# The dense products of a two-layer decoder step on one core: one plain fp32 product in place of three rounded ones

## The chip, the cores and the metric

The kernel is one program for one core of one Trainium2 chip. The metric is device microseconds of one execution. Three executions of the kernel before took 2755.71, 2757.65 and 2760.05 us, a median of 2757.65 us. TensorE (PE in the rows) multiplies, VectorE (DVE) and ScalarE (ACT) do elementwise work, GpSimd (POOL) casts and masks, SyncE (SP) issues the transfers.

## The reference, cut to what matters

The reference is one inference step of a decoder trunk of two layers for 1024 prompt tokens and 32 sample tokens (8 sequences of 4), all in fp32. In outline, per layer:

```
h   = rmsnorm(x) * (1 + sc1) + sh1
p   = h @ w_in + b_in                      # 1024 -> about 2700 columns
ha  = mLSTM over chunks of 128 tokens      # heads of 48 and 96
hb  = causal pooling in windows 2, 4, 8, 16, then a 64x64 product per group
hc  = attention with forget gates, prompt and paged cache
x   = x + g1 * (concat(ha, hb, hc) @ w_out)          # 1024 x 1024
h2  = rmsnorm(x) * (1 + sc2) + sh2
x   = x + g2 * (square(relu(h2 @ w_up)) @ w_down)    # 1024 -> 4096 -> 1024
```

The shifts, scales and gates (sh, sc, g) come from a product of the condition rows with `w_ada`. The products with `w_in`, `w_out`, `w_up` and `w_down` are called dense here; all tokens, 1056 columns, pass through them.

## The kernel before, in words

Activations lie feature-major in SBUF: a tile of 128 features by 1056 tokens per row group, 8 such tiles for a width of 1024. A dense weight matrix is cut into panels of 1024 x 128 values (512 KB). A panel produces 128 output features for all tokens. It is multiplied in 3 parts of 352 tokens, each part over 8 tiles k of the contraction, into one PSUM bank per part. There are 21 panels of `w_in` per layer, 8 of `w_out` and 64 of the MLP (`w_ff` holds the up and the down panels), 186 in all.

Each product of a weight tile w and an activation tile a, both fp32, is made as three products of rounded values (type fp32r): high weights times high activations, high weights times low activations, low weights times high activations. `part_product` (L303) issues the three, and `third` in the projection (L855) has its own copy of that loop:

```
for w, a in ((wh, high), (wh, low), (wl, high)):
    last = nc.tensor.matmul(PS[:, 3 * p + part, 0:CW], w[:, k, :], a[:, k, part * CW:(part + 1) * CW], ...)
```

The halves are made beside it. `stream` (L277) gives the four functions of a weight stream. `load` (SP) brings panel n to one of two `raw` buffers, after the panel that lay there has been split. `split_high` (POOL, L295) casts it into `whi`. `split_low` (DVE, L300) subtracts to get `wlo`. PE waits for the count `split`. The homes are two pairs `whi`, `wlo`; the late six panels of `w_out` and of the last MLP group have six pairs of their own (`ohi`/`olo`, `dhi`/`dlo`). For activations, ACT writes the high half (`aH`, `hH`) and DVE the low half (`aL`, `hL`): `modulate` and `lower_half` (L236, L245) for the first norm, `high` and `low` in `phase_norm` (L580) for the later ones, three DVE operations per up panel in the MLP (L2434 and the two after it), and `mix_high` and `mix_low` (L2145, L2346) with copies on ACT (L2308) for the mixed heads before `w_out`.

The program is a row of blocks, each of them ended by all engines together: a start block (condition rows of the first layer, squares, past sums), and per layer a projection, an attention and an output-and-MLP block. In the projection the panels are multiplied one third at a time and the small products of the mLSTM, the pooling and the condition rows lie between the thirds in an order that is written out. The attention block has no dense products; all its products are of plain fp32 values, bar a few in bf16 and fp32r. In the MLP, `panel` (L311) and `panel_by_tile` (L325) follow each other, with 16 small matmuls of a condition row after the first third of some panels. `by_phases` (L2183) multiplies the 8 panels of `w_out`, and the last 8 of the MLP, first for two thirds of the tokens and then for the last third, so that the norm of the first tokens is made beside the products of the last.

Small products of plain fp32 values are there already. One of them has the very shape of a dense product: `pool_product` (L875, matmul at L882) multiplies a 128 x 128 block-diagonal weight with a 128 x 1056 fp32 tile in parts of 352 columns:

```
for n in range(NCH):
    last = nc.tensor.matmul(PS[:, 3 + n, 0:CW], par[:, PARAM["wpool"]][:, j * P:(j + 1) * P],
                            ubar[j][:, n * CW:(n + 1) * CW], start=True, stop=True)
```

It is called for j = 0 and 1 in each of the two layers, with NCH = 3 parts: 12 matmul calls in all.

Of the kernel before, what the change touches and what calls it, by code (L numbers as in the profile page):

```python
# [59 lines left out]
def trunk(nc, xT, cT, consts, suffix, params, g_final, w_first, first_params, w_ada, next_params, w_in, w_out, w_ff, state, hist, kv, lfT, pages,  # L60
# [35 lines left out]
    hH = tile("hH", [P, KT, TOK], F0 + 2 * KT * ROW, F32R)  # L96
    hL = tile("hL", [P, KT, TOK], F0 + KT * ROW, F32R)
# [3 lines left out]
    ohi = [tile(f"ohi{i}", [P, KT, P], aH0 + 8192 * i, F32R) for i in range(6)]  # L101
    olo = [tile(f"olo{i}", [P, KT, P], aH0 + 8192 * i + 4096, F32R) for i in range(6)]
    dhi = [tile(f"dhi{i}", [P, KT, P], F0 + 24 * ROW - 49152 + 8192 * i, F32R) for i in range(6)]
    dlo = [tile(f"dlo{i}", [P, KT, P], F0 + 24 * ROW - 49152 + 8192 * i + 4096, F32R) for i in range(6)]
# [62 lines left out]
    HALVES = ("chain", "few", "scaled", "modded", "high", "low")  # L167
# [68 lines left out]
    def modulate(act, N, sc, sh, tiles=range(KT)):  # L236

        for k in tiles:
            t = plain[k % 4]
            act.wait_ge(N["scaled"], k + 1)  # L240
            nc.scalar.activation(t[:], t[:], ACT.Identity, scale=mod[:, sc + k, 0:1], bias=mod[:, sh + k, 0:1]).then_inc(N["modded"], 1)
            act.wait_ge(N["modded"], k + 1)
            nc.scalar.activation(aH[:, k, 0:SEQ], t[:], ACT.Copy).then_inc(N["high"], 1)

    def lower_half(dve, N, k):  # L245

        dve.wait_ge(N["high"], k + 1)
        nc.vector.tensor_tensor(aL[:, k, 0:SEQ], plain[k % 4][:], aH[:, k, 0:SEQ].bitcast(F32), ALU.subtract).then_inc(N["low"], 1)

    def scale_tile(dve, N, k):  # L250

        if k >= 4:
            dve.wait_ge(N["low"], k - 3)
        nc.vector.tensor_tensor(two(plain[k % 4][:]), two(x[:, k, 0:SEQ]), PS[:, 6:8, :], ALU.mult).then_inc(N["scaled"], 1)

    def scale_rows(dve, N, sc, sh):
# [3 lines left out]
        def sample_columns():  # L260
# [5 lines left out]
            link(nc.vector.tensor_tensor(f4, f4, token(sh), ALU.add))  # L266
            link(nc.vector.tensor_copy(aH[:, :, SEQ:TOK], few[:]))
            nc.vector.tensor_tensor(aL[:, :, SEQ:TOK], few[:], aH[:, :, SEQ:TOK].bitcast(F32), ALU.subtract).then_inc(N["few"], 1)
        scale_tile(dve, N, SCALED_EARLY)
        sample_columns()  # L270
        lower_half(dve, N, 1)
        for k in range(SCALED_EARLY + 1, KT):
            scale_tile(dve, N, k)
            lower_half(dve, N, k - 1)
        lower_half(dve, N, KT - 1)

    def stream(name, source, spot=lambda n: n % 2, home=lambda n: (whi[n % 2], wlo[n % 2]), freed=lambda n: NCH * (n - 1) if n >= 2 else 0, landed_before=0):  # L277

        loaded = [sem(f"{name}_loaded{i}") for i in range(2)]
        s = {n: sem(f"{name}_{n}") for n in ("high", "split", "done", "room", "used")}  # L280

        def landed(n):
            return 16 * sum(spot(i) == spot(n) for i in range(landed_before, n + 1))
# [19 lines left out]
    def part_product(p, part, k, high, low, home=None):  # L303
# [7 lines left out]
    def panel(pe, s, n, high, low, beside=None, after=None):  # L311

        pe.wait_ge(s["split"], n + 1)
        for part in range(NCH):
            if n >= 2:
                pe.wait_ge(s["room"], NCH * (n - 2) + part + 1)
            for k in range(KT):
                last = part_product(n % 2, part, k, high, low)
# [6 lines left out]
    def panel_by_tile(pe, s, n, high, low, tile_ready, beside=None, after=None):  # L325

        pe.wait_ge(s["split"], n + 1)
        if n >= 2:
            pe.wait_ge(s["room"], NCH * (n - 1))
        for k in range(KT):  # L330
            tile_ready(k)
            for part in range(NCH):
                last = part_product(n % 2, part, k, high, low)
# [6 lines left out]
    def panel_pair(pe, s, N, high, low):  # L340

        for k in range(KT):
            pe.wait_ge(N["low"], k + 1)
            if k == 0:
                for p in range(2):
                    pe.wait_ge(s["split"], p + 1)
                    for part in range(NCH - 1):
                        part_product(p, part, k, high, low)
                pe.wait_ge(N["few"], 1)
            for p in range(2):  # L350
                for part in range(NCH - 1 if k == 0 else 0, NCH):
                    last = part_product(p, part, k, high, low)
# [23 lines left out]
    i_norm.update(norm("norm1", ROOTS + ("scaled", "modded", "high", "low")))  # L376
    SCALED_EARLY = 2
    i_par = sem("in_parameters")
    i_w, first_load, first_high, first_low = stream("in", lambda n: w_in[n:n + 1])
# [4 lines left out]
    with nc.Block() as block:  # L384
# [51 lines left out]
        def _(pool):  # L436
# [7 lines left out]
            for n in range(2):  # L444
                first_high(pool, n)
# [66 lines left out]
        def _(dve):  # L512
# [38 lines left out]
            first_low(dve, 0)  # L551
            lower_half(dve, i_norm, 0)
            dve.wait_ge(i_norm["low"], 1)
            dve.wait_ge(a_moved, BLOCKS)
            dve.wait_ge(a_padded, 3)
            dve.wait_ge(i_w["split"], 1)
# [23 lines left out]
    def phase_norm(S, N, first, dest, sc, sh):  # L580

        dh, dl = dest
# [33 lines left out]
        def scale(dve, ph, k):  # L616
# [4 lines left out]
            if k >= free:  # L621
                dve.wait_ge(N["low"], i - free + 1)
# [3 lines left out]
        def high(act, ph, k):  # L626
            act.wait_ge(N["scaled"], KT * (first + ph) + k + 1)
            nc.scalar.activation(dh[:, k, prompt(ph)], buffer(ph, k)[:, 0:tokens(ph)], ACT.Identity, bias=mod[:, sh + k, 0:1]).then_inc(N["high"], 1)

        def low(dve, ph, k):  # L630
            dve.wait_ge(N["high"], KT * (first + ph) + k + 1)
            r = prompt(ph)
            nc.vector.scalar_tensor_tensor(dl[:, k, r], buffer(ph, k)[:, 0:tokens(ph)], mod[:, sh + k, 0:1], dh[:, k, r].bitcast(F32),
                                           ALU.add, ALU.subtract).then_inc(N["low"], 1)

        def samples(dve, link):
# [6 lines left out]
            link(nc.vector.tensor_tensor(f4, f4, token(sh), ALU.add))  # L643
# [1978 lines left out]
```

## Time and profile before

| what | value |
|---|---|
| median of three executions | 2757.65 us |
| profiled execution | 2763.0 us |
| its span (first to last instruction) | 2761.3 us |
| PE busy | 2688.6 us, 97% |
| DVE busy | 1233.8 us, 45% |
| ACT busy | 639.5 us, 23% |
| POOL busy | 263.3 us, 10% |
| granted TensorE clock, mean | 0.992 |
| mean DMA rate | 107 GB/s |

A matmul's record lasts from its issue until its end is modelled, so records of following matmuls overlap, and the mean duration in a group is longer than the distance from one start to the next. Busy time of an engine is the union of its records. The distance between starts (the pitch) is what a long run of matmuls costs; it is read from how long a merged run of records lasts and how many records it has. The granted clock is a share of 2.4 GHz; 0.5 is the lower level, 1.2 GHz.

### The profile page before, as it was taken

The page shows a single profiled execution, that of the slowest core. Times are in us where ns is not written, and L with a number is a line of the kernel's source. Part 1 is how long each engine was busy: PE and PEld are TensorE (multiplying, and loading weights), DVE is VectorE, ACT ScalarE, POOL GpSimd, SP SyncE. Part 2 cuts the span into 40 slices and gives each one's busy share as a digit, 9 for nine tenths or more (in the row PEclk, how much of TensorE's full clock was granted, in tenths as well). Part 3 has the DMA queues.
Part 4 walks back from the last instruction along what each step waited for, and adds up shares of the span by engine and source line. Part 5 has one row for each costly group of instructions (what it writes and reads, how often), then busy time and mean ns, then how long its engine had stood idle before and what let it go on. Part 6 is the DMA issues. An engine that isn't in the chain of part 4 may idle for free. (4 is left out here: it accounts for less than half of the span.)

```text
span 2761.3 us, 48567 instructions
## 1 busy us (share of the span) xinstructions
PE 2688.6 (97%) x20596; PEld 2504.3 (91%) x20596; DVE 1233.8 (45%) x2223; ACT 639.5 (23%) x1058; POOL 263.3 (10%) x330
## 2 busy tenths in 40 slices
PE   6999999999999999999999999999999999999998
PEld 4999976699999999999999999667999999999998
DVE  5725535647423423324357354455653242242344
ACT  4324334423111101000132432443220000000012
POOL 0100100020000000000111011001000000000010
PEclk9999989999999999999999999899999999999999
DMA  8541178731222221111134102896112111111111
GB/s 308 160 102 39 62 256 313 252 117 46 90 79 92 77 92 59 57 47 46 62 113 120 52 32 103 319 331 216 47 54 77 46 47 46 47 54 46 47 60 65
DMA packets 107449, 295.37 MB, mean 107 GB/s; under 512 B 19669, under 2 KB 32854, under 8 KB 105442
## 3 DMA queue, kind: packets, MB, share of 16 engines
q1 hardware_dynamic: 107074, 291.49, 31.0%
q8 instruction: 163, 2.67, 0.4%
q0 software_dynamic: 160, 0.79, 0.1%
q14 instruction: 52, 0.43, 0.0%
HBM read 269.61 MB, written 22.63 MB: 106 GB/s over the span
## 5 line engine op out<-in xcount | busy, mean ns | idle before, releaser
L307 PE MATMUL PS<-hH,whi 128*128 128x352 f32 x1632 | 531.9, 326 | 4.8 <-PEq L1604 2.9
L307 PE MATMUL PS<-hL,whi 128*128 128x352 f32 x1632 | 523.2, 321 | 0.0
L307 PE MATMUL PS<-hH,wlo 128*128 128x352 f32 x1632 | 522.8, 320 | 0.0
L307 PE MATMUL PS<-aH,whi 128*128 128x352 f32 x1344 | 438.6, 326 | 3.7 <-PEq L384 3.2
L307 PE MATMUL PS<-aL,whi 128*128 128x352 f32 x1344 | 431.5, 321 | 0.0
L307 PE MATMUL PS<-aH,wlo 128*128 128x352 f32 x1344 | 431.3, 321 | 0.0
L295 POOL CAST whi<-raw 128x1024 fp32r<-128x1024 f32 x158 | 167.3, 1059 | 1660.9 <-PE PS L307 1328.3
L307 PEld LDWEIGHTS PS<-hH,whi 128*128 128x128 f32 x1632 | 306.2, 188 | 12.3 <-issue 7.2
L307 PEld LDWEIGHTS PS<-hL,whi 128*128 128x128 f32 x1632 | 306.7, 188 | 0.0
L307 PEld LDWEIGHTS PS<-hH,wlo 128*128 128x128 f32 x1632 | 305.9, 187 | 0.0
L861 PE MATMUL PS<-aH,whi 128*128 128x352 f32 x912 | 303.5, 333 | 1.9 <-ACT F L1071 1.9
L861 PE MATMUL PS<-aH,wlo 128*128 128x352 f32 x912 | 293.6, 322 | 0.0
L861 PE MATMUL PS<-aL,whi 128*128 128x352 f32 x912 | 293.2, 322 | 0.0
L307 PEld LDWEIGHTS PS<-aH,whi 128*128 128x128 f32 x1344 | 252.8, 188 | 9.0 <-issue 4.5
L307 PEld LDWEIGHTS PS<-aL,whi 128*128 128x128 f32 x1344 | 253.3, 188 | 0.0
L307 PEld LDWEIGHTS PS<-aH,wlo 128*128 128x128 f32 x1344 | 252.5, 188 | 0.0
L300 DVE TENSOR_TENSOR wlo<-raw,whi 128x1024 fp32r<-128x1024 f32 x160 | 195.1, 1219 | 120.7 <-POOL whi L295 119.2
L2434 DVE TENSOR_TENSOR aH<-ev 128x1056 fp32r<-128x1056 f32 x64 | 83.9, 1311 | 272.3 <-ACT ev L2320 272.3
L2320 ACT ACTIVATE ev<-PS 128x1056 f32<-128x1056 f32 x64 | 67.5, 1055 | 573.3 <-PE PS L307 573.3
L861 PEld LDWEIGHTS PS<-aH,whi 128*128 128x128 f32 x912 | 171.7, 188 | 10.5 <-issue 4.2
L861 PEld LDWEIGHTS PS<-aL,whi 128*128 128x128 f32 x912 | 172.1, 189 | 0.4
L861 PEld LDWEIGHTS PS<-aH,wlo 128*128 128x128 f32 x912 | 171.9, 189 | 0.0
(370 smaller groups left out, 3568.8 us busy)
## 6 DMA issues: line engine op xcount, KB each, us to landing
KVp<-kv SPq DMA_DIRECT2D x256, 384.0 KB, 5.4
raw<-w_ff SPq DMA_DIRECT2D x128, 512.0 KB, 3.5
raw<-w_in SPq DMA_DIRECT2D x42, 512.0 KB, 3.5
wad_single<-w_ada SPq DMA_DIRECT2D x40, 512.0 KB, 3.5
wad<-w_ada SPq DMA_DIRECT2D x32, 512.0 KB, 5.3
x_spill<-x SPq DMA_DIRECT2D x2, 4224.0 KB, 12.9
wada<-w_first SPq DMA_DIRECT2D x8, 1024.0 KB, 7.6
raw<-w_out SPq DMA_DIRECT2D x16, 512.0 KB, 3.5
```

The lines of the kernel that those rows point to most:

```text
L295: nc.gpsimd.tensor_copy(home(n)[0][:], raw[spot(n)][:]).then_inc(s["high"], 1)
L300: nc.vector.tensor_tensor(wl[:], raw[spot(n)][:], wh[:].bitcast(F32), ALU.subtract).then_inc(s["split"], 1)
L307: last = nc.tensor.matmul(PS[:, 3 * p + part, 0:CW], w[:, k, :], a[:, k, part * CW:(part + 1) * CW], start=k == 0 and w is wh and a is hig ...
L861: last = nc.tensor.matmul(PS[:, part, 0:CW], w[:, k, :], a[:, k, part * CW:(part + 1) * CW], start=k == 0 and w is whi[n % 2] and a is aH, ...
L2320: nc.scalar.activation(three(ev[n % 2][:]), banks(n % 2), ACT.Relu).then_inc(s["room"], NCH)
L2434: link(nc.vector.tensor_tensor(aH[:, j, :], t, t, ALU.mult))
```

## The change

Each dense product is one matmul of the fp32 weights as they come from memory and of the fp32 activations. The tiles `aL`, `hL`, `whi`, `wlo` and the six pairs go. `load` writes a panel into a ring of four buffers (or the six single homes, and `raw` for the first two panels of `w_out`) once the panel four back has been multiplied; PE waits for the transfer itself (`arrived`). No cast and no subtraction of a weight panel is left. ACT or DVE writes the activation once. The product with `w_out` reads the mixed heads where they lie in `F`. The counts `high`, `low` and `split` go, and what waited for them waits for `modded`, for `done` or for the transfer. The list of panels, their order, the parts of 352 columns and all other products stay.

```
-    aH = tile("aH", [P, KT, TOK], aH0, F32R)
-    aL = tile("aL", [P, KT, TOK], aL0, F32R)
+    aH = tile("aH", [P, KT, TOK], aH0)
-    whi = [tile(f"whi{s}", [P, KT, P], W0 + 4096 * (2 + s), F32R) for s in range(2)]
-    wlo = [tile(f"wlo{s}", [P, KT, P], W0 + 4096 * (4 + s), F32R) for s in range(2)]
+    ring = [tile(f"ring{s}", [P, KT, P], W0 + 4096 * (2 + s)) for s in range(4)]
...
-            nc.scalar.activation(t[:], t[:], ACT.Identity, scale=mod[:, sc + k, 0:1], bias=mod[:, sh + k, 0:1]).then_inc(N["modded"], 1)
-            act.wait_ge(N["modded"], k + 1)
-            nc.scalar.activation(aH[:, k, 0:SEQ], t[:], ACT.Copy).then_inc(N["high"], 1)
-
-    def lower_half(dve, N, k):
-
-        dve.wait_ge(N["high"], k + 1)
-        nc.vector.tensor_tensor(aL[:, k, 0:SEQ], plain[k % 4][:], aH[:, k, 0:SEQ].bitcast(F32), ALU.subtract).then_inc(N["low"], 1)
+            nc.scalar.activation(aH[:, k, 0:SEQ], t[:], ACT.Identity, scale=mod[:, sc + k, 0:1], bias=mod[:, sh + k, 0:1]).then_inc(N["modded"], 1)
...
         def load(sp, n):
-            before = max((m for m in range(n) if spot(m) == spot(n)), default=-1)
-            if before >= 0:
-                sp.wait_ge(s["split"], before + 1)
-            sp.dma_start(raw[spot(n)][:], source(n).rearrange("a p k n -> (a p) k n")).then_inc(loaded[spot(n)], 16)
-
-        def split_high(pool, n):
-            pool.wait_ge(loaded[spot(n)], landed(n))
+            if landed(n) > 16:
+                sp.wait_ge(loaded[n % 4], landed(n) - 16)
             if freed(n):
-                pool.wait_ge(s["done"], freed(n))
-            nc.gpsimd.tensor_copy(home(n)[0][:], raw[spot(n)][:]).then_inc(s["high"], 1)
-
-        def split_low(dve, n):
-            wh, wl = home(n)
-            dve.wait_ge(s["high"], n + 1)
-            nc.vector.tensor_tensor(wl[:], raw[spot(n)][:], wh[:].bitcast(F32), ALU.subtract).then_inc(s["split"], 1)
-        return s, load, split_high, split_low
+                sp.wait_ge(s["done"], freed(n))
+            sp.dma_start(home(n)[:], source(n).rearrange("a p k n -> (a p) k n")).then_inc(loaded[n % 4], 16)
+
+        def arrived(eng, n):
+            eng.wait_ge(loaded[n % 4], landed(n))
+        return s, load, arrived
...
-        wh, wl = home or (whi[p], wlo[p])
-        for w, a in ((wh, high), (wh, low), (wl, high)):
-            last = nc.tensor.matmul(PS[:, 3 * p + part, 0:CW], w[:, k, :], a[:, k, part * CW:(part + 1) * CW],
-                                    start=k == 0 and w is wh and a is high, stop=k == KT - 1 and w is wl)
-        return last
+        w = home or ring[n % 4]
+        return nc.tensor.matmul(PS[:, 3 * (n % 2) + part, 0:CW], w[:, k, :], a[:, k, part * CW:(part + 1) * CW],
+                                start=k == 0, stop=k == KT - 1)
...
                     for k in range(KT):
-                        for w, a in ((whi[n % 2], aH), (whi[n % 2], aL), (wlo[n % 2], aH)):
-                            last = nc.tensor.matmul(PS[:, part, 0:CW], w[:, k, :], a[:, k, part * CW:(part + 1) * CW],
-                                                    start=k == 0 and w is whi[n % 2] and a is aH, stop=k == KT - 1 and w is wlo[n % 2])
+                        last = nc.tensor.matmul(PS[:, part, 0:CW], ring[n % 4][:, k, :], aH[:, k, part * CW:(part + 1) * CW],
+                                                start=k == 0, stop=k == KT - 1)
...
-            if n < KT + 2:
-                return 2 * KT + n - KT + 1
-            if n < KT + 4:
-                return third_done(n - 2)
             if n < NP - KT + 2:
-                return NCH * (n - 1)
+                return third_done(n - 4)
...
-                by_phases(0, (hH, hL), lambda part, k: pe.wait_ge(mixed, KT * part + k + 1))
+                by_phases(0, F[:, OA:OA + KT, :], None)
...
-                        link(nc.vector.tensor_tensor(aH[:, j, :], t, t, ALU.mult))
-                        link(nc.vector.tensor_tensor(t, t, t, ALU.mult))
-                        nc.vector.tensor_tensor(aL[:, j, :], t, aH[:, j, :].bitcast(F32), ALU.subtract).then_inc(s["used"], 1)
+                        nc.vector.tensor_tensor(aH[:, j, :], t, t, ALU.mult).then_inc(s["used"], 1)
```

## Rows read from the trace of the kernel before

**Rows 1.** The page, part 1: engine, busy us, share of the span, instructions.

```profile
PE 2688.6 (97%) x20596; PEld 2504.3 (91%) x20596; DVE 1233.8 (45%) x2223; ACT 639.5 (23%) x1058; POOL 263.3 (10%) x330
```

**Rows 2.** Waits of PE: engine, line, released by, us in total, times, longest.

```profile
PE PS L474 <- DMA wada<-w_first: 22.5, 4, 6.7
PE PS L1744 <- DMA KVp<-kv: 10.8, 9, 3.0
...
PE PS L307 <- PEq L384: 3.2, 1, 3.2
PE PS L307 <- PEq L1604: 2.9, 2, 1.4
...
PE PS L307 <- DVE olo L300: 1.9, 2, 0.9
...
PE PS L307 <- issue: 1.3, 2, 0.7
```

**Rows 3.** Chain that ended last: start us, us, what, records.

```profile
2128.79 591.57 PE PS L307 x3720
...
2755.96 2.95 DVE out_rows L2385 x6
```

**Rows 4.** Groups by form on PE: shapes, records, busy us, mean ns, idle before.

```profile
L307 PE MATMUL PS<-hH,whi 128*128 128x352 f32 x1632 | 531.9, 326 | 4.8 <-PEq L1604 2.9 <-issue 1.3 <-DVE wlo L300 0.2
...
L307 PE MATMUL PS<-aH,whi 128*128 128x352 f32 x1344 | 438.6, 326 | 3.7 <-PEq L384 3.2 <-DVE aL L268 0.4
...
L861 PE MATMUL PS<-aH,whi 128*128 128x352 f32 x912 | 303.5, 333 | 1.9 <-ACT F L1071 1.9
...
L307 PE MATMUL PS<-hH,ohi 128*128 128x352 f32 x288 | 93.3, 324 | 2.0 <-DVE olo L300 1.9
L307 PE MATMUL PS<-aH,dhi 128*128 128x352 f32 x288 | 93.1, 323 | 0.1
```

**Rows 5.** Line L882, the pooling product: records, duration ns min/median/max, starts, shapes.

```profile
L882 PEld LDWEIGHTS PS<-ubar,par x24: 186/190/192, 156.3 to 1529.3; 128*128 128x128 f32 x24
L882 PE MATMUL PS<-ubar,par x24: 457/459/563, 156.3 to 1529.6; 128*128 128x352 f32 x24
```

**Rows 6.** Timeline of PE at the two pooling products of layer 0: start us, us.

```profile
156.34 2.04 PE L882 MATMUL PS<-ubar,par 128*128 128x352 f32 x6
...
171.96 1.94 PE L882 MATMUL PS<-ubar,par 128*128 128x352 f32 x6
```

**Rows 7.** Timeline of PE at a condition row within an MLP panel.

```profile
1002.51 0.62 PE L2164 MATMUL PS<-wad_single,cs 128*9 128x128 f32 x16
1003.06 0.43 PE L307 MATMUL PS<-aH,whi 128*128 128x352 f32 x1
1003.33 0.32 PE L307 MATMUL PS<-aL,whi 128*128 128x352 f32 x1
```

**Rows 8.** Windows, 401 to 551: us, busy by engine (PE PEld DVE ACT POOL), clock, DMA.

```profile
401.00:551.00 150.00, 142.33 (x1894) 94.53 (x1886) 87.33 (x245) 63.06 (x147) 5.27 (x18) 1.00 0.82 292
```

**Rows 9.** The page, part 5: the casts and subtractions of weight panels.

```profile
L295 POOL CAST whi<-raw 128x1024 fp32r<-128x1024 f32 x158 | 167.3, 1059 | 1660.9 <-PE PS L307 1328.3
...
L300 DVE TENSOR_TENSOR wlo<-raw,whi 128x1024 fp32r<-128x1024 f32 x160 | 195.1, 1219 | 120.7 <-POOL whi L295 119.2
```

**Rows 10.** The page, part 6: panel transfers, count, KB each, us to landing.

```profile
raw<-w_ff SPq DMA_DIRECT2D x128, 512.0 KB, 3.5
raw<-w_in SPq DMA_DIRECT2D x42, 512.0 KB, 3.5
...
raw<-w_out SPq DMA_DIRECT2D x16, 512.0 KB, 3.5
```

**Rows 11.** Timeline at the end of the start block.

```profile
52.15 0.18 DVE L532 TENSOR_TENSOR mod<-PS,nxt 128x18 f32<-128x18 f32 x1 [0.68 <-PE PS L485]
...
53.38 1.22 DVE L248 TENSOR_TENSOR aL<-plain,aH 128x1024 fp32r<-128x1024 f32 x1
...
55.28 0.63 PE L307 MATMUL PS<-aH,whi 128*128 128x352 f32 x1 [3.17 <-PEq L384]
```

More of the change, by code:

```diff
@@ L166, in trunk @@
     ROOTS = ("summed", "rooted", "inverted", "spread")
-    HALVES = ("chain", "few", "scaled", "modded", "high", "low")
+    HALVES = ("chain", "few", "scaled", "modded")
     def norm(name, parts):
@@ L270, in scale_rows, with stream @@
         sample_columns()
-        lower_half(dve, N, 1)
         for k in range(SCALED_EARLY + 1, KT):
             scale_tile(dve, N, k)
[L274 to L280, printed above, removed]
+    def stream(name, source, home=lambda n: ring[n % 4], freed=lambda n: 5 if n == 4 else NCH * (n - 3) if n > 4 else 0, landed_before=0):
+        loaded = [sem(f"{name}_loaded{i}") for i in range(4)]
+        s = {n: sem(f"{name}_{n}") for n in ("done", "room", "used")}
@@ L311, in panel, with part_product @@
-    def panel(pe, s, n, high, low, beside=None, after=None):
-        pe.wait_ge(s["split"], n + 1)
+            if landed(n) > 16:
+                sp.wait_ge(loaded[n % 4], landed(n) - 16)
+            if freed(n):
+                sp.wait_ge(s["done"], freed(n))
[3 more added lines that the diff above has]
+        return s, load, arrived
+    def part_product(n, part, k, a, home=None):
+        w = home or ring[n % 4]
+        return nc.tensor.matmul(PS[:, 3 * (n % 2) + part, 0:CW], w[:, k, :], a[:, k, part * CW:(part + 1) * CW],
+                                start=k == 0, stop=k == KT - 1)
@@ L314, in panel @@
+    def panel(pe, s, arrived, n, a, beside=None, after=None):
+        arrived(pe, n)
         for part in range(NCH):
@@ L317, in panel @@
             for k in range(KT):
-                last = part_product(n % 2, part, k, high, low)
+                last = part_product(n, part, k, a)
             last.then_inc(s["done"], 1)
@@ L323, in panel, with panel_by_tile @@
             after(n)
-    def panel_by_tile(pe, s, n, high, low, tile_ready, beside=None, after=None):
-        pe.wait_ge(s["split"], n + 1)
+    def panel_by_tile(pe, s, arrived, n, a, tile_ready, beside=None, after=None):
+        arrived(pe, n)
         if n >= 2:
@@ L332, in panel_by_tile @@
             for part in range(NCH):
-                last = part_product(n % 2, part, k, high, low)
+                last = part_product(n, part, k, a)
             if k == 2 and beside:
@@ L351, in panel_pair @@
                 for part in range(NCH - 1 if k == 0 else 0, NCH):
-                    last = part_product(p, part, k, high, low)
+                    last = part_product(p, part, k, a)
                 if k == KT - 1:
@@ L627, in high @@
             act.wait_ge(N["scaled"], KT * (first + ph) + k + 1)
[L628 to L634, printed above, removed]
+            nc.scalar.activation(dh[:, k, prompt(ph)], buffer(ph, k)[:, 0:tokens(ph)], ACT.Identity, bias=mod[:, sh + k, 0:1]).then_inc(N["modded"], 1)
         def samples(dve, link):
@@ L751, in _ @@
                     if n == 2:
-                        sp.wait_ge(N["low"], KT)
+                        sp.wait_ge(N["modded"], KT)
+                        sp.wait_ge(N["few"], 1)
                     for g in loads_at.get(n, ()):
@@ L1015, in _ @@
                 if begun:
-                    pe.wait_ge(s["split"], 2)
                     sums(pe, 1)
@@ L1024, in _ @@
                                 if part == NCH - 1 and n == 0:
-                                    pe.wait_ge(N["low"], k + 1)
-                                last = part_product(n, part, k, aH, aL)
+                                    pe.wait_ge(N["modded"], k + 1)
+                                last = part_product(n, part, k, aH)
                                 if part == 0 and k == 5:
@@ L2129, in _ @@
                             sp.dma_start(nxt[:], next_params[l]).then_inc(nxt_loaded, 16)
-                    if n == KT:
-                        sp.wait_ge(s["split"], KT)
                     for i in ada_of(n):
-                        if i > 2 * KT:
+                        if i == 2 * KT:
+                            sp.wait_ge(s["done"], 2 * KT + 2)
+                        else:
                             sp.wait_ge(ada_rows, extra + i)
                         sp.dma_start(wad_single[:], w_ada[l * CONDS + i]).then_inc(ada_single, 16)
+                if not last_layer:
+                    for n in range(NP, AHEAD):
+                        arrived(sp, n)
                 if last_layer:
@@ L2172, in fold_rows, with third @@
                         nc.tensor.matmul(PS[:, 7, 0:9], mrow[:, 0:P], c("fold"), start=True, stop=True).then_inc(ada_folded, 1)
-                def third(n, part, operands, tile_ready=None, half=None):
+                def third(n, part, operand, tile_ready=None, half=None):
                     for k in range(KT):
@@ L2304, in by_phases @@
                         square_part(run, ph, KT - 1)
-                for part in range(2):
-                    for k in range(0 if part else MIXED_EARLY, KT):
-                        nc.scalar.activation(hH[:, k, cut(part)], F[:, MIX[k], cut(part)], ACT.Copy).then_inc(high, 1)
                 nc.scalar.activation(SA["spare"][:], c("eps"), ACT.Sqrt)
@@ L2389, in by_phases @@
                 def by_phases(run):
-                    _, _, _, invert, scale, _, low, _ = (mid, end)[run]
+                    _, _, _, invert, scale, _, _ = (mid, end)[run]
                     final = run and last_layer
@@ L2397, in by_phases @@
                                 invert(dve, 0)
-                            if ph and not final:
-                                for k in tiles_beside.get(j - 1, ()):
-                                    low(dve, 0, k)
                             for k in beside:
```

206 lines of the change are left out of this document (52 added, 154 removed).

## The prediction

> **What bounds the kernel now.** I read the shares of busy time first: PE is busy 97% of the span, DVE 45%, ACT 23%, POOL 10% [rows 1]. The reader is to see that only TensorE has no slack. Second, the waits of PE [rows 2]: the two longest, 22.5 us for the first condition weights and 10.8 us for keys and values, stand in the start block and in the attention, where no dense product is; the waits in front of dense products are 3.2, 2.9, 1.9 and 1.3 us. Third, the chain that ended last [rows 3]: it holds one unbroken piece of 591.57 us with 3720 dense matmuls, and the tail behind the last product is a few short DVE pieces. So the time is the number of matmuls times their pitch, and the work that splits weights and activations lies almost wholly beside it.
>
> **Dense products before.** The pitch of a rounded matmul of 352 columns is 591.57 / 3720 = 0.1590 us [rows 3]. A product is three of them, 0.4771 us. How many products there are is the count of the first of each three, by form: 1632 + 1344 + 912 + 288 + 288 = 4464 [rows 4]. A check from the transfers: 128 + 42 + 16 = 186 panels [rows 10], each of 8 tiles by 3 parts, again 4464. They fill 4464 x 0.4771 = 2130 us.
>
> **A plain product.** The trace of before has plain fp32 matmuls of exactly this form, 128x128 weights and 128x352 moving values, in the pooling product. Its code makes 12 calls; the trace has 24 matmuls and 24 weight loads for them [rows 5]. So a plain product is two matmuls on the engine, each with its own weight load. The median record lasts 459 ns, where the rounded ones that wait for nothing last 323 on average [rows 5, 4]: longer by 136 ns, nearly the 146.7 ns that 352 columns take at 2.4 GHz. Each of the two thus streams the columns twice. The pitch: six records at 171.96 last 1.94 us together, the last of them 0.459, so five pitches are 1.48 us and one is 0.296 us [rows 6]; 2 x 352 columns at 2.4 GHz are 0.2933. I take 0.2955 us (the printed times are rounded to 10 ns, so five pitches leave 2 ns of doubt), hence 0.591 us for a product against 0.477.
>
> The weight loads last 186 to 192 ns there [rows 5], less than the pitch of 295, so they stay hidden. That the pooling product's weights are the same for three parts changes nothing in it, since it loads them again each time.
>
> Bounds for this term: from below 0.5867 us a product (the columns alone, four times 146.7 ns), +489 us in all. From above, the six records at 156.34, which come behind small matmuls of another shape: 2.04 - 0.46 = 1.58 us, 0.316 a record [rows 6], 0.632 a product, +692 us in all. I take the row at 171.96, because it follows dense matmuls directly, as nearly every product of the new kernel does. The term: 4464 x (0.5910 - 0.4771) = 4464 x 0.1139 = **+508.6 us**.
>
> **The passage from small matmuls to dense ones.** After the 16 small matmuls of a condition row the first dense matmul and the next stand 0.27 us apart instead of 0.16 [rows 7]. The pooling product at 156.34, which follows such small ones, lasts 2.04 instead of 1.94 us [rows 6]. It is the same 0.1 us with a rounded and with a plain follower, so it belongs to the change of shape and not to the type: it stays, cost 0.
>
> **The splits of the weight panels.** 158 casts on POOL of 1.06 us and 160 subtractions on DVE of 1.22 us go [rows 9], with those of the six-pair homes. PE had waited for them only 1.9 us, twice before the third panel of `w_out` [rows 2]. That goes: -1.9 us. The rest was hidden under a panel of matmuls, 72 x 0.159 = 11.4 us, and is worth nothing.
>
> **The splits of the activations.** At the start the first product waits for the block's end, which waits for `aL`: DVE is done with it at 54.60 and the product starts 0.68 us later [rows 11]. Without this cast and subtraction, and without the first panel's, DVE's last work is the addition that ends at 52.33. The first product then starts at about 53.0: -2.3 us. Before `w_out` ACT, DVE and POOL no longer make halves; the wait at the block's beginning (2.9 us in two layers [rows 2]) is mostly the common end of the attention block, and one subtraction fewer in front of it may save a few tenths. The 1.3 us of "issue" before the first MLP panel depend on a DVE queue that loses its subtractions; I count them as gone, -1.3 us. In the MLP the three DVE operations per up panel become one. They stood beside 11.4 us of matmuls: 0. Sum of the stalls that go: -1.9 - 2.3 - 1.3 = -5.5, with the few tenths **-6 us**. Bounds: 0, and all four waits in front of dense products, 3.2 + 2.9 + 1.9 + 1.3 = -9.3 us.
>
> **The new waits.** PE now waits for the transfer of a panel, SP for the multiplication of the panel four back. Queued behind SP's wait are the loads of the next panels, the condition weights and, in the projection, the outputs and the state. A panel lands 3.5 us after its issue [rows 10] and lasts 24 x 0.591 = 14.2 us on PE. In the MLP SP also waits for the condition row of the panel before it, which holds a load back until about one and two thirds of a panel ahead of its use, 24 us for 3.5. Cost 0; if this cover failed, each late panel would cost up to 3.5 us, and PE waits for everything behind it. The six late panels of `w_out` are all issued at the block's beginning beside the reload of x. The first of them is due after 32 products, 19 us. Also 0. The ACT and DVE work per panel gets 14.2 us where it had 11.4, so no wait for a PSUM bank comes in.
>
> **The rest.** The attention, the start's condition rows and the tail keep every instruction but two small subtractions. Cost 0, with 3 us either way.
>
> **A rule of the skill beside this.** The Trainium skill, "FP8 and Floating Point Precision", TensorE Precision Notes, says that true FP32 takes four passes through the array. That agrees with two records of two column streams each. Its page "TensorE: Matmul & The Clock Gate", Back-to-back issue gap, gives N/2.4 + 2.5 ns a matmul when warm, 149 ns for 352 columns. As an estimate from that page, with four passes priced as four matmuls, a product takes 597 ns, a growth of 535 us and 3287 us in the end. The row has 2.5 ns at most twice a product, not four times, and the same page's gap is 10 ns below the 159 ns that the rounded matmuls show here.
>
> **The sum.** The profiled execution took 2763.0 us with a span of 2761.3, so 1.7 lies around it. 2763.0 + 508.6 - 6 = 3265.6 us. That execution was 5.3 us above the median of the runs shown (2757.65); on the median, 2757.65 + 502.6 = **3260 us**.
>
> **Rivals.**
>
> *A plain product costs one half, not two.* This is the mechanism that would make the kernel faster: if the second record of a product were not there for weights that come straight from memory, a product would take 0.2955 us, and 4464 of them 1319 us, 811 less than before: 2757.65 - 811 - 6 = 1941 us. It decides from 0.478 us a product down (0.4771 + 6/4464), which is 1.62 of the measured halves. For it speaks only that the two records of one call are nowhere named as one product; against it the plain count of 24 records for 12 calls. The Trainium skill, "Perfetto Trace Analysis", Engine Utilization, halves the array's output rate for FP32_LOW_HIGH, which read as a rule for a whole product gives this case; read as a rule for each of two records it gives mine. The trace speaks for the second. Chance 3%, and the same place holds the case that the matmuls aren't made as plain ones at all.
>
> *The clock falls.* A product that keeps the array busy in another pattern could lose the granted clock. Each microsecond at the lower level does half the work of one at 2.4 GHz, so if a tenth of the 2638 us of dense work fell to it, 264 us would be added: 3524; for one hundredth 26 us, 3286. Against it: 150 us of the attention, nearly all plain fp32 products, at a granted 1.00 with PE busy 142 us [rows 8]. Chance 3%.
>
> *The passage price at every product.* If a plain product with new weights each time always paid the 0.1 us of the row at 156.34, 446 us would come on top, 3706 us; if once per part of 8 products, 56 us, 3316 us. Against it: the six at 171.96 don't pay it, although each loads weights. Chance 3%.
>
> *More is freed than the waits show.* All waits in front of dense products go, the pitch is at the columns' own 0.5867, and the attention runs 5 us shorter: 2757.65 + 489 - 9 - 5 = 3233 us. For it: DVE loses 195 us of panel subtractions [rows 9]. Against it: where PE is 100% busy there is nothing to free. Chance 4%.
>
> **How the numbers follow.** The forecast has 87%: 3260 us, from 3237 (the lower pitch, 489 - 9) to 3287 (a pitch of 0.594 and 12 us in waits that the first use of a ring may bring). The fourth rival touches the low end. I set the range at 3236 to 3290; outside lie the other three rivals and the edges, below 20% together. What a measurement of this kernel can tell from no change is 0.2%, 5.5 us. Faster by more: 0.03, from the first rival. Within: 0.01. Slower: 0.96.
>
> **What would show it.** In the trace after: 8928 dense matmul records in place of 13392, in pairs at the form 128x352, of about 460 ns, with a pitch of 0.2955 us (a piece of the chain of N of them lasts 0.2955 N; a panel 14.2 us). PE's busy share at 97 to 98%. No cast at POOL on a panel. The start's dense product at about 53 us. The attention blocks within 3 us of their lengths before. The prediction is wrong if 4464 dense records appear, if the pitch leaves 0.293 to 0.298, if the granted clock in the MLP is under 1.00, or if PE waits for a ring transfer.

## The result and the profile after

The kernel after takes 3261.27 us (median of three, 3260.69 to 3261.54), against 2757.65 before: a ratio of 1.1825, 95% interval 1.1798 to 1.1852. The forecast was 3260 us. On another chip, five executions of it beside nine of the kernel before gave medians of 3259.92 and 2761.55 us, a ratio of 1.1799 (1.1783 to 1.1815).

The first lines are the page of the kernel after, part 1 (engine, busy us, share, instructions), which answers to [rows 1].

```profile
span 3259.0 us, 38943 instructions
...
PE 3192.2 (98%) x16132; PEld 2059.1 (63%) x16132; DVE 777.7 (24%) x1797; ACT 617.8 (19%) x1022; POOL 46.9 (1%) x124
```

DVE lost 456 us of work and POOL 216 us, and the time went up by 18%: PE was the bound before and is it now. Next the groups by form on PE of the kernel after, which answer to [rows 4] (shapes, records, busy us, mean ns, idle before).

```profile
L282 PE MATMUL PS<-hH,ring 128*128 128x352 f32 x3072 | 922.1, 461 | 1.6 <-issue 1.3
L282 PE MATMUL PS<-aH,ring 128*128 128x352 f32 x2688 | 808.7, 461 | 1.0 <-PEq L358 1.0
L807 PE MATMUL PS<-aH,ring 128*128 128x352 f32 x1824 | 560.8, 463 | 0.9 <-ACT F L1016 0.8
L282 PE MATMUL PS<-F,outs 128*128 128x352 f32 x576 | 171.3, 459 | 0.1
L282 PE MATMUL PS<-aH,downs 128*128 128x352 f32 x576 | 171.3, 459 | 0.1
L282 PE MATMUL PS<-F,raw 128*128 128x352 f32 x192 | 58.1, 461 | 1.7 <-PEq L1533 1.7
```

The records add up to 3072 + 2688 + 1824 + 576 + 576 + 192 = 8928, twice 4464: each product is two matmuls, as in the pooling product, and they last as long (459 to 463 ns on average, against a median of 459 there [rows 5]). The chain that ended last has the same unbroken piece of the last MLP as [rows 3] (start us, us, what, records), now with two records where it had three:

```profile
2478.43 733.77 PE PS L282 x2480
...
3253.68 2.95 DVE out_rows L2269 x6
```

733.77 / 2480 = 0.29588 us a record, 0.5918 a product. For the same 1240 products the piece of before took 591.57 us, so this piece alone grew by 142.2. Over all: 4464 x (0.5918 - 0.4771) = +512 us.

The waits of PE in the kernel after that answer to [rows 2] (us in total, times, longest; PEq is PE's own sequencer, here at the start of a block):

```profile
PE PS L446 <- DMA wada<-w_first: 22.0, 4, 6.9
PE PS L1665 <- DMA KVp<-kv: 12.6, 11, 3.1
...
PE PS L282 <- PEq L1533: 1.7, 2, 0.9
...
PE PS L282 <- issue: 1.3, 2, 0.7
PE PS L282 <- PEq L358: 1.0, 1, 1.0
```

The wait for `olo` is gone, that at the end of the start block fell from 3.2 to 1.0, that at the end of the attention from 2.9 to 1.7. The "issue" of 1.3 us is still there. No wait for a panel's transfer is among the waits of this profile.

By stretch, from the starts of the first and last dense matmul around each attention in the two profiled executions (spans 2761.3 and 3259.0), with the products of the stretch times 0.1147 us:

| stretch | before, us | after, us | difference | from the pitch | rest |
|---|---|---|---|---|---|
| start, to the first dense matmul | 55.3 | 50.8 | -4.5 | 0 | -4.5 |
| projection 0 (504 products) | 317.9 | 371.4 | +53.6 | +57.8 | -4.2 |
| attention 0 | 180.3 | 178.4 | -1.8 | 0 | -1.8 |
| w_out, MLP 0, projection 1 (2232) | 1174.7 | 1429.6 | +254.9 | +256.0 | -1.1 |
| attention 1 | 179.1 | 178.8 | -0.3 | 0 | -0.3 |
| w_out, MLP 1 (1728) | 841.9 | 1038.1 | +196.2 | +198.2 | -2.0 |
| tail | 12.1 | 11.7 | -0.4 | 0 | -0.4 |

The differences add up to 497.7 us, the growth of the span: 512.0 from the pitch, less 14.3. The profiled execution of before was 5.3 us above its median, so on the medians the growth is 503.6.

### The profile page after: what moved, and what is told of

It is laid out like the page before. It is cut to its first block and busy times, and to the rows that moved or that the text cites. A ratio compares the mean times of both kernels' runs of the same rounds, so it can differ in the third digit from the quotient of the medians.

```text
span 3259.0 us, 38943 instructions
## 1 busy us (share of the span) xinstructions
PE 3192.2 (98%) x16132; PEld 2059.1 (63%) x16132; DVE 777.7 (24%) x1797; ACT 617.8 (19%) x1022; POOL 46.9 (1%) x124
## 5 line engine op out<-in xcount | busy, mean ns | idle before, releaser
L282 PE MATMUL PS<-hH,ring 128*128 128x352 f32 x3072 | 922.1, 461 | 1.6 <-issue 1.3
L282 PE MATMUL PS<-aH,ring 128*128 128x352 f32 x2688 | 808.7, 461 | 1.0 <-PEq L358 1.0
L282 PEld LDWEIGHTS PS<-hH,ring 128*128 128x128 f32 x3072 | 579.6, 190 | 322.7 <-issue 7.2
L282 PEld LDWEIGHTS PS<-aH,ring 128*128 128x128 f32 x2688 | 508.3, 190 | 282.2 <-issue 6.9
L807 PE MATMUL PS<-aH,ring 128*128 128x352 f32 x1824 | 560.8, 463 | 0.9 <-ACT F L1016 0.8
L807 PEld LDWEIGHTS PS<-aH,ring 128*128 128x128 f32 x1824 | 341.1, 190 | 186.4 <-issue 3.7
L2298 DVE TENSOR_TENSOR aH<-ev 128x1056 f32<-128x1056 f32 x64 | 80.5, 1258 | 535.4 <-ACT ev L2211 535.4
L282 PE MATMUL PS<-F,outs 128*128 128x352 f32 x576 | 171.3, 459 | 0.1
L282 PE MATMUL PS<-aH,downs 128*128 128x352 f32 x576 | 171.3, 459 | 0.1
L282 PEld LDWEIGHTS PS<-F,outs 128*128 128x128 f32 x576 | 109.3, 190 | 61.2 <-PE PS L573 0.7
L282 PEld LDWEIGHTS PS<-aH,downs 128*128 128x128 f32 x576 | 109.3, 190 | 61.2 <-PE PS L573 0.7
L1937 ACT ACTIVATE Trow<-Trow,lowest 128x128 f32<-128x128 f32 (+7 forms) x96 | 73.9, 770 | 94.8 <-DVE lowest L1798 94.8
## 6 DMA issues: line engine op xcount, KB each, us to landing
ring<-w_ff SPq DMA_DIRECT2D x116, 512.0 KB, 3.6
ring<-w_in SPq DMA_DIRECT2D x42, 512.0 KB, 3.7
wad_single<-w_ada SPq DMA_DIRECT2D x40, 512.0 KB, 3.6
wad<-w_ada SPq DMA_DIRECT2D x32, 512.0 KB, 5.2
x_spill<-x SPq DMA_DIRECT2D x2, 4224.0 KB, 13.6
outs<-w_out SPq DMA_DIRECT2D x12, 512.0 KB, 9.9
```

The lines of the kernel that those rows point to most:

```text
L282: return nc.tensor.matmul(PS[:, 3 * (n % 2) + part, 0:CW], w[:, k, :], a[:, k, part * CW:(part + 1) * CW], start=k == 0, stop=k == KT - 1)
L807: last = nc.tensor.matmul(PS[:, part, 0:CW], ring[n % 4][:, k, :], aH[:, k, part * CW:(part + 1) * CW], start=k == 0, stop=k == KT - 1)
L1937: nc.scalar.activation(Trow[i % 2][e][:, 0:n], Trow[i % 2][e][:, 0:n], ACT.Exp, scale=-1.0, bias=lowest[:, i % 4, e:e + 1], accum_out=sums ...
L2298: nc.vector.tensor_tensor(aH[:, j, :], t, t, ALU.mult).then_inc(s["used"], 1)
```

## The experiments

Each stands with its edit against the kernel that it starts from. The times of e2, e3, e4 and e7 are single executions.

**Plain products with all splitting kept (e1, and e9 on the chip of the second timing).**

```
-        for w, a in ((wh, high), (wh, low), (wl, high)):
-            last = nc.tensor.matmul(..., w[:, k, :], a[:, k, ...], ...)
+        return nc.tensor.matmul(..., wh[:, k, :].bitcast(F32), high[:, k, ...].bitcast(F32), start=k == 0, stop=k == KT - 1)
```

> The kernel before with all its splitting kept, but one plain fp32 matmul of the high halves in place of the three rounded ones; the low halves are made and not used, so the result leaves them out. Theory (the time is the pitch of the plain product and the splits lie beside it): a product of 0.5917 us as in the kernel after, 4464 x (0.5917 - 0.4771) = +511.6 us, and of the 8 us that the kernel after gained in waits none: 2757.65 + 511.6 = 3269 us, 7 to 9 above the kernel after. Rival (the splits disturb PE when they run beside it, so the kernel after gained more by their going): over 3280 us. Second rival (the splits are hidden completely and the gain at the start is by the clock's phase): 3261 to 3264.

Measured: 3267.57 us (four executions, 3265.38 to 3271.32), ratio to the before of its chip (2763.89) 1.1829; 3269 was expected. The chips differ by some us, so the gain of the splits' going needed both kernels on one chip:

> The kernel after, on the same chip as the next two, so that they can be compared without a difference of chips. Expected 503 us above the kernel before of the same chip, give or take 3.

> The kernel of e1 once more (all splitting kept, one plain matmul a product), beside the kernel after on one chip. Theory (the splits lie beside PE, and their going is worth the few waits in front of dense products): 4 to 9 us above the kernel after; the first profile's span was 4.6 above. Rival (they are worth nothing at all): within 2 us.

Measured on one chip, five executions each: 3259.92 (kernel after) and 3268.76 (splits kept), 8.8 us apart, with intervals of the ratio to before that don't overlap (1.1783 to 1.1815 and 1.1819 to 1.1852). The kernel after stands 498.4 us above the before of this chip, below the 500 to 506 that I expected. The matmul itself makes all of the growth: e9 stands 507.2 us above before, and the last MLP's piece in e1 has the pitch of the kernel after:

```profile
2482.76 733.77 PE PS L306 x2480
```

The going of the splits takes back 8.8 us of it, 2% of the change. In e9's profile the waits in front of dense products stand as before, except the one for `olo`:

```profile
PE PS L306 <- PEq L382: 3.2, 1, 3.2
PE PS L306 <- PEq L1601: 2.9, 2, 1.4
...
PE PS L858 <- ACT F L1068: 1.9, 1, 1.9
...
PE PS L306 <- issue: 1.3, 2, 0.7
```

`olo` is made there as in the kernel before, yet PE no longer waits for it: the slower products ahead of it cover the same subtraction. The slower product alone thus earns that part of my 6 us, whatever becomes of the splits.

The profiles say where the rest lies. From the start of the first to that of the last dense product of the last stretch (w_out and MLP 1), the kernel after, e1 and e9 all take 1038.1 us: there the splits are worth nothing. The two profiled executions of this chip differ by 9.3 us: 1.2 before the first dense product, 2.8 in projection 0, 2.4 in attention 0, 3.5 in the middle stretch. In e9 three waits are longer by 4.4 us in all (3.2 against 1.0, 2.9 against 1.7, 1.9 against 0.9). Most of the rest are short falls of the granted clock among dense products, which e9 has in this execution and the kernel after has not. Windows of before, behind its wait of 1.9 us for ACT (columns: PE busy, PEld, DVE, ACT, POOL, granted clock, DMA):

```profile
83.90:87.30 3.40, 3.40 (x13) 3.40 (x12) 0.00 (x0) 0.61 (x1) 3.21 (x5) 0.50 0.51 165
87.30:90.70 3.40, 3.40 (x23) 3.40 (x23) 1.23 (x1) 3.35 (x4) 1.80 (x6) 1.00 0.00 0
```

The same of e9, behind the same wait:

```profile
88.30:91.70 3.40, 3.40 (x7) 2.03 (x6) 0.00 (x0) 0.93 (x1) 3.21 (x6) 0.50 0.51 154
91.70:95.10 3.40, 3.40 (x13) 2.12 (x12) 1.23 (x1) 3.35 (x4) 1.48 (x4) 1.00 0.02 5
```

The first line of each is at the lower level, the second at full clock. About half as many matmuls pass at the lower level, so one such fall costs some 1.7 us, an estimate from these lines. e9's profile has three among dense products (at 88.3, 610.5 and 2020.2), e1's has none with the same kernel. So the falls vary from one execution to the next. Whether the splits make them more frequent stays open, and so does what makes up about half of the 8.8 us.

**Plain products over half the columns (e4).** Against the kernel after:

```
+        c0 = (k % 2) * (CW // 2)
-        return nc.tensor.matmul(PS[..., 0:CW], w[:, k, :], a[:, k, part * CW:(part + 1) * CW], ...)
+        return nc.tensor.matmul(PS[..., c0:c0 + CW // 2], w[:, k, :], a[:, k, part * CW + c0:part * CW + c0 + CW // 2], ...)
```

> The kernel after with each plain matmul over 176 columns in place of 352 (even tiles the first, odd tiles the second half of a part; half of each contraction is left out). Theory (each of the two matmuls of a product streams its columns twice at 2.4 GHz, and its weight load is hidden): a pitch of 2 x 176 / 2.4 + 2.5 = 149 ns, 4464 x (0.5917 - 0.298) = 1311 us less, 1950 us. Rival (the 159 ns of the rounded matmuls is what a weight load of this kind costs, whatever is streamed): a pitch of 159 ns here too, 2039 us... that is 4464 x 0.318 = 1420 us of dense work. Second rival (a fixed cost is the larger part of the plain pitch): over 170 ns, over 2130 us.

Measured: 1970.53 us. The chain's long piece (start, us, what, records):

```profile
1566.87 367.66 PE PS L283 x2464
```

367.66 / 2464 = 0.1492 us. From 176 to 352 columns the pitch goes from 0.1492 to 0.2959, 0.1467 us for 176 columns more, or 0.83 ns a column: two cycles of 2.4 GHz. A bf16 matmul of 352 columns (e5, below) has a pitch of 151 ns, at most 0.43 ns a column, about one cycle. So each of the two matmuls of a product spends two column times on every column, and what is left, 0.1492 - 0.1467 = 2.5 ns, is fixed; the weight load is hidden down to 149 ns. The time can't tell columns streamed twice from columns at half rate. The first theory holds; the "load" and the "fixed cost" rivals fall. The total is 20 us above the theory's 1950; 8 of them lie in projection 0 and 6 in the middle stretch, and I didn't divide them further.

**Two and one of the three rounded products (e2, e3).** Against the kernel before; the third, or the second and third, are left out, all halves are still made:

```
-        for w, a in ((wh, high), (wh, low), (wl, high)):
+        for w, a in ((wh, high), (wh, low)):          # e2
+        for w, a in ((wh, high),):                    # e3
```

> The kernel before without the third rounded matmul of each product (low weights times high activations is left out; the low weights are still made). Theory (the time is the number of rounded matmuls by their pitch): 4464 x 0.159 = 710 us less, 2048 us, if nothing else becomes the bound: a panel then takes 7.6 us on PE, and per up panel DVE has 1.3 + 1.3 + 1.3 + 1.2 = 5.1 us. Rival (the pitch depends on what is next to a matmul, the second load of the high weights being cheap): the pitch of those left is 0.155 or 0.162 and the time 2010 or 2075.

> The kernel before with the first rounded matmul of each product alone (both products with low halves are left out; the halves are still made). Theory (PE alone bounds): 1420 us less, 1338 us, in which a panel takes 3.8 us on PE. Rival (the splits are only hidden because PE is slow): per up panel DVE has about 5.1 us and per down panel about 3.3, so DVE or the split chain bounds the MLP at 5 us an up panel and the whole ends at 1420 to 1550 us, with PE waiting for wlo and aL. I give the rival 80%.

Measured: 2159.16 us (e2, 2048 expected) and 1876.07 us (e3, 1338 by the first theory and at most 1550 by the second). Both forecasts were too low.

In e2 the rivals' times (2010 and 2075) fail as well. Its long MLP piece is 353.69 us for 2208 records, a pitch of 0.1602 where the theory had 0.159. The missing 111 us lie 24 in projection 0, 62 in the middle stretch and 25 in the last, against their products' share. PE waits there more than before (`olo` 7.9 us, condition weights 13.3) and the mean clock is 0.971; I didn't divide it further.

In e3 the cover is gone. Timeline of e3 within the MLP (start us, us, engine):

```profile
801.28 1.05 POOL L295 CAST whi<-raw 128x1024 fp32r<-128x1024 f32 x1 [4.86 <-DMA raw<-w_ff]
...
802.36 1.23 DVE L300 TENSOR_TENSOR wlo<-raw,whi 128x1024 fp32r<-128x1024 f32 x1 [0.93 <-POOL whi L295]
...
803.61 6.27 SPq L289 DMA_DIRECT2D raw<-w_ff  x2
803.64 4.14 PE L307 MATMUL PS<-hH,whi 128*128 128x352 f32 x24 [1.79 <-DVE wlo L300]
...
807.23 1.04 POOL L295 CAST whi<-raw 128x1024 fp32r<-128x1024 f32 x1 [4.91 <-DMA raw<-w_ff]
```

One turn of the split chain is 5.95 us (801.28 to 807.23). Of a layer's 64 MLP panels, 40 go through a single raw buffer. SP loads it once the subtraction has read it, the panel lands 3.6 us later, then the cast of 1.05, then the subtraction of 1.23 behind `aL` on DVE. PE's 24 records of a panel last 4.1 us. This chain existed in the kernel before too, under 11.4 us of matmuls a panel. Against the 5 us a panel of my second theory it makes 80 x 0.95 = 76 us, not the whole 326 above its upper end. PE also waits in the projections (37.7 us for `heads`, 29.4 for condition weights, 19.0 for `wlo`), and the mean clock is 0.884; the shares stay open.

**One rounded product, no low halves made (e8).** Against e3:

```
-            nc.vector.tensor_tensor(wl[:], raw[spot(n)][:], wh[:].bitcast(F32), ALU.subtract).then_inc(s["split"], 1)
+            dve.sem_inc(s["split"], 1)
# and likewise for every low half of an activation
```

> The kernel of e3 (one rounded matmul a product; both products with low halves are left out) without making the low halves: every subtraction becomes a bare count on DVE, the casts of the high halves stay. Theory (e3 was held at 5.9 us a panel in the MLP by a ring of waits: transfer into the one raw buffer 3.6, cast 1.05, subtraction 1.2): without the subtraction 4.7 us a panel for the 80 panels with one raw buffer, PE's own 3.85 us for the others; the clock stays nearer to full; 1400 to 1500 us. Rival (PE alone would bound once DVE is free): 1340 to 1370. Second rival (DVE's order of work, not the subtractions, held the panels): above 1600.

Measured: 1617.78 us (1610.75 to 1623.29), ratio 0.5851 (0.5833 to 0.5870). The turn in the MLP is as expected, 4.77 us:

```profile
701.69 4.14 PE L306 MATMUL PS<-hH,whi 128*128 128x352 f32 x24 [0.69 <-DVEq L299]
...
706.46 4.12 PE L306 MATMUL PS<-hH,whi 128*128 128x352 f32 x24 [0.62 <-DVEq L299]
```

The total is 118 us above my range and in that of the second rival, above 1600. In the MLP the turn refutes that rival: it is the sum of transfer and cast. Elsewhere it may hold in part: I had counted the MLP and not the projections and the phases. In projection 0 (60 to 260) PE is busy 157 of 200 us, the clock stands at 0.91, and over the run PE waits 14.2 us in the projections for DVE's count of a panel and 28.1 for condition weights. It is the fastest of all, and it isn't the same arithmetic: each product keeps only the rounded values' own precision.

**Three bf16 products (e5).** The halves are bf16 and not fp32r, so they hold fewer bits:

```
-    aH = tile("aH", [P, KT, TOK], aH0, F32R)
+    aH = tile("aH", [P, KT, 2 * TOK], aH0, BF16)[:, :, 0:TOK]
-    aL = tile("aL", [P, KT, TOK], aL0, F32R)
+    aL = tile("aL", [P, KT, TOK, 2], aL0, BF16)[:, :, :, 0]
# hH, hL and the weights' homes likewise; .bitcast(F32) goes from the subtractions
```

> The kernel before with the halves held as bf16 and not as fp32r: three bf16 matmuls a product, high by high, high by low, low by high; casts and subtractions as before, the low halves of the activations with a step of two elements. The halves hold fewer bits, so the product is coarser. Theory (a bf16 matmul costs its columns once, 352 / 2.4 = 146.7 ns and a little): a pitch of 149 ns against 159, 13392 x 0.010 = 134 us less, 2624 us. Rival (the weight load, of which a part is not hidden, sets the pitch, and it is shorter or longer for bf16): at 147 ns 2597, at 159 ns 2757 us. Second rival (the low halves' step of two elements slows the stream): a third of the matmuls slower, over 2760 us.

Measured: 2644.17 us (2642.11 to 2645.12), ratio 0.9574 (0.9558 to 0.9590): it beats both kernels. The forecast was 2624. Its long piece:

```profile
2042.33 562.21 PE PS L307 x3720
```

562.21 / 3720 = 0.1511 us, 8 ns less than the rounded 0.1590; 13392 x 0.0079 = 106 us of the 118 gained on its chip (2762.58 before). The step of two elements costs little: the matmuls that read it last 319 ns on average, the others 312 and 313.

**A ring of two in the MLP (e6).** Against the kernel after:

```
-                return third_done(n - 4)
+                return third_done(n - 2)
-            return ring[n % 4]
+            return ring[n % 2]
```

> The kernel after with a ring of two in place of four for the panels of the MLP; the projection keeps four. Theory (a panel is on PE for 14.2 us and lands 3.6 us after its issue, so two buffers hide it): within 3 us of the kernel after, 3259 to 3264 us. Rival (the ring of four carries part of what the splits' going gave): each of 116 panels waits, at least 0.5 us each, over 3315 us.

Measured: 3260.83 us (3259.94 to 3263.24). No wait of PE for a panel appears. In the MLP four buffers are worth nothing over two; two hide 3.6 us of landing under 14.2. The projection kept its four.

**Rounded products over half the columns (e7).** Against the kernel before, cut as in e4.

> The kernel before with each of the three rounded matmuls over 176 columns in place of 352 (even tiles the first, odd tiles the second half of a part; half of each contraction is left out). Theory (the rounded pitch of 159 ns is the columns at 146.7 ns and a fixed 12 ns): 73 + 12 = 86 ns where PE doesn't wait. Rival (a weight load of 128 columns bounds from below): 107 ns or more, up to 159 where it is the load alone that sets the pitch of the kernel before. The time depends on the split chain as well, since a panel then has 6.2 to 7.7 us on PE against 5.1 us of DVE: 1800 to 2060 us. Read from the distance of matmuls in the MLP.

Measured: 2630.69 us, 570 more than the upper end of what I expected. At full clock the long piece gives the pitch, 0.1117 us, so the rival is right that it lies well above 86 ns. But most of the 570 us went to the clock. Windows of e7 (us, PE busy, PEld, DVE, ACT, POOL, granted clock, DMA):

```profile
700.00:900.00 200.00, 200.00 (x1053) 192.50 (x1053) 46.13 (x60) 15.66 (x23) 12.45 (x12) 0.50 0.19 64
1100.00:1200.00 100.00, 100.00 (x945) 98.45 (x945) 51.39 (x52) 14.02 (x17) 16.27 (x12) 1.00 0.29 95
...
516.10:1072.50 556.40, 555.41 (x2869) 535.65 (x2868) 175.61 (x234) 67.29 (x109) 42.11 (x41) 0.50 0.18 62
```

The pitch is from the long piece of e7's chain, 369.93 / 3312:

```profile
2178.32 369.93 PE PS L308 x3312
```

PE never waits in the first two windows, yet in the first the granted clock is at the lower level and only 1053 matmuls pass in 200 us, against 945 in 100 us. The counts hold small matmuls too; the distance of two dense ones at the lower level stands in the timeline, 0.21 us against 0.1117:

```profile
700.09 0.41 PE L308 MATMUL PS<-hH,whi 128*128 128x176 f32 x1
700.30 0.41 PE L308 MATMUL PS<-hL,whi 128*128 128x176 f32 x1
```

The long stretches at the lower level are 516.1 to 1072.5, 1335.3 to 1485.5 and 1922.4 to 2154.5 us, each with PE busy for over 99% of it. Over the run some 4400 dense matmuls start at it, and at 0.10 us more for each that is about 440 us of the 570, an estimate from these records.

## Why the prediction was right

**The product.** The step that carried it was reading the price of a plain product from the one place in the trace before where its shape stood, and counting 24 records for 12 calls [rows 5]. The records after are in that number. The pitch I took, 0.2955, measured 0.2959; the term came out at 512.0 us where I had 508.6. e4 shows the mechanism under it, four column times a product against three. That the weight loads stay hidden came true, but not for the reason I gave, that their records (190 ns) are shorter than the pitch: in e4 the records last 190 ns beside a pitch of 149. Three rounded matmuls cost 477 ns and not 3 x 146.7 = 440, so the ratio is 1.24, not 4/3.

**What the splits were worth.** I had 6 us from waits; e9 against the kernel after shows 8.8. The slower product also shortens what stands beside it: e9 is 507.2 us above before and not 512.0, 4.8 less. Together that is 13.6 us on this chip and 512.0 - 503.6 = 8.4 on the first, where I had 6.

The product's term was 3.4 us too small, and so was this one, which counts the other way. That the forecast fell within 1.3 us of the first measurement is in part luck: two small misses cancelled.

Of the terms, `olo` went (but not because of the splits' going, as e9 shows), the start block's end was sized at 2.3 us and its wait fell by 2.2, and the 1.3 us of "issue" did not go: naming DVE's subtractions as its cause was wrong. What made up for it I had not priced: one wait of the first projection for ACT fell from 1.9 to 0.8 us, and those at the attention's ends by 1.2, more than the "few tenths". That 1.9 us stands before a dense product in [rows 4] and is missing from my list of such waits, which called itself complete. Neither sum nor range had the short falls of the clock, of which the profile of before has one among dense products (83.9) and that of the kernel after one (2010.1).

The first dense product at 50.8 us in the profiled execution was earlier than my 53; on the other chip it came at 53.4. The granted clock had gone up for 3.4 us (44.0 to 47.5) in the first of these and not in the second. The other profiles agree: with such a rise before the first product it starts at 50.6 (e6) without splits and at 53.5 and 54.5 (e1, e9) with them; without a rise at 53.4 and, in before, 55.3. So I read the difference as the clock's phase; no run changed it alone.

**The covers.** PE waits for no ring transfer, and e6 shows that in the MLP even half the ring would do. The attention blocks came within 3 us. The granted clock is 1.00 from 450.2 to 2010.1 us, which holds the first MLP, and in the last MLP as well, so the clock rival fell:

```profile
2600.00:2800.00 200.00, 200.00 (x678) 128.46 (x677) 20.17 (x30) 14.71 (x14) 0.00 (x0) 1.00 0.12 37
```

(Windows of the kernel after, in the last MLP: 678 matmuls in 200 us.)

**Four column times a product.** The four passes of the Trainium skill, "FP8 and Floating Point Precision", TensorE Precision Notes, agree with e4. The Trainium skill, "TensorE: Matmul & The Clock Gate", Back-to-back issue gap, gives a warm isolated matmul a fixed 2.5 ns beside its columns. Here 2.5 ns stand twice a product, not four times: 2 x (293.3 + 2.5) = 591.6 ns against the measured 591.8. The faster rival, one half a product, is refuted by the 8928 records.

**The upper end.** The 3287 us of the forecast doesn't add up: 4464 x (0.594 - 0.4771) = 521.8, and with 12 us of waits and the 6 freed that is 3285.5. The result doesn't touch it.

**The passage price.** It didn't come at each product. In e4 and after, a dense matmul follows a dense one at 296 or 149 ns nearly everywhere, and in the kernel after some 160 distances stand about 0.1 us above, at the passages from small matmuls.

## What to carry to other kernels

When PE is the bound, a change of number format is priced by its pitch at the very shape, and the trace often has that shape already in some small product: count its records against its calls, take the pitch from a run of them, and multiply. Work that other engines lose is worth little more than the waits that PE had for it (8.8 us here, half of them seen as waits, for the 672 us of work that DVE and POOL lost). Before making PE's part much shorter, write down the turn of every chain that now lies under it (here 3.6 + 1.05 + 1.23 us behind one buffer), since it is the next bound.

## What the runs showed of the hardware

- A rounded (fp32r) matmul of 128x128 weights has a pitch of 159 ns at 352 columns and 112 at 176, so it isn't columns plus a constant: the difference is 47 ns for 73 ns of columns. A bf16 matmul of 352 columns has 151 ns, a plain half of 176 columns, with the same 352 column times, 149. The rounded one pays 8 to 10 ns more at 352 columns; what in it costs them stays open.
- The granted clock fell to its lower level under rounded matmuls of 176 columns with PE 100% busy (0.50 from 700 to 900 us of e7, and from 516.1 to 1072.5 without a break). Under plain matmuls of 176 columns at a pitch of 149 ns it had falls of 3.4 to 10.2 us only, outside the tail (e4: mean 0.987). Leaving half of the columns out of the rounded matmuls thus gave back little: the run took 2631 us against 2763 with all of them, though 3312 of its records passed at full clock in 370 us.
- In two runs where PE waits more the mean granted clock is lower too: e3, with PE idle for 22% of the span, has 0.884, and e8, with 16%, 0.931, against 0.993 for the kernel after with 2%. Idle time is not all there is to it: e7, with PE idle for 4%, has 0.794.
- The clock's short falls differ between executions of one kernel: the profile of e9 has three of 3.4 us among dense products, that of e1, the same kernel, none.
